# Order of GpSimd's weight splits around the attention pairs, and one VectorE operation for the low halves of h

## What was changed

GpSimd's program is put in another order. In swa and mla the third gate tile (index 2) is no longer split at the end of a pair, behind its load, but at the beginning of the next pair; in swa that is behind the split of the next query tile, and between swa and mla it is behind the stage boundary. In the last mla pair each fox tile is split as soon as the gate tile whose high part shares its place is done, so that the third fox tile is now split before the boundary too. In both norms ScalarE no longer writes the shifted h back; VectorE adds the shift and subtracts the rounded part in one operation.

```diff
--- before.py
+++ after.py
@@ -1162,9 +1162,8 @@
                 for k in range(KT):
                     act.wait_ge(stream_scaled.sem, stream_scaled.at(stage, layer, 0, k + 1))
                     shift = modT[:, b + k:b + k + 1]
-                    fn((hH if stage == "norm1" else h_parts[0])[:, k, :], hT[:, k, :], ACT.Identity, bias=shift)
-                    last = fn(hT[:, k, :], hT[:, k, :], ACT.Identity, bias=shift)
-                    last.then_inc(h_hi_done, 1)
+                    fn((hH if stage == "norm1" else h_parts[0])[:, k, :], hT[:, k, :], ACT.Identity, bias=shift
+                       ).then_inc(h_hi_done, 1)
                 leave(act)
 
             def square(stage, layer, step, n, parts, slot):
@@ -1501,8 +1500,10 @@
                             pool.sem_inc(held, 1)
                             nc.gpsimd.dma_start(z_dram[:, ds((step * STEP_GATES + (first + i)) * T, T)], mixT[:, i % 2, :]
                                                 ).then_inc(z_stored[i].sem, 16)
-                            if more:
+                            if more and i < 2:
                                 split_gate(where, step + 1, i)
+                            if where == "mla" and not more:
+                                split_tile("fox", 0, i)
 
                     if stage == "norm1":
                         for i in range(STEP_GATES):
@@ -1512,23 +1513,24 @@
                         for n in range(1, 7):
                             split_tile("shared", 0, n)
                     if stage == "swa":
-                        for i in range(STEP_GATES):
+                        for i in range(2):
                             split_gate("swa", 0, i)
                         with pool.Fori(0, PAIRS - 1) as step:
                             split_tile("swa", step, 0)
+                            split_gate("swa", step, 2)
                             pass_gates("swa", step, 0, True)
 
                         pool.sem_inc(tile_high.sem, 1)
                         pool.sem_inc(tile_split.sem, 1)
+                        split_gate("swa", PAIRS - 1, 2)
                         pass_gates("swa", PAIRS - 1, 0, True)
                     if stage == "mla":
                         with pool.Fori(0, PAIRS - 1) as step:
+                            split_gate("mla", step, 2)
                             pass_gates("mla", step, PAIRS * STEP_GATES, True)
+                        split_gate("mla", PAIRS - 1, 2)
                         pass_gates("mla", PAIRS - 1, PAIRS * STEP_GATES, False)
-                        for n in range(2):
-                            split_tile("fox", 0, n)
                     if stage == "fox":
-                        split_tile("fox", 0, 2)
                         with pool.Fori(1, PAIRS) as step:
                             for n in range(3):
                                 split_tile("fox", step, n)
@@ -1621,14 +1623,14 @@
                     for k in range(KT):
                         dve.wait_ge(h_hi_done, layer * (2 * KT) + (k + 1))
                         dve.sem_inc(held, 1)
-                        tt(hL[:, k, :], hT[:, k, :], hH[:, k, :].bitcast(F32), ALU.subtract)
+                        stt(hL[:, k, :], hT[:, k, :], modT[:, k:k + 1], hH[:, k, :].bitcast(F32), ALU.add, ALU.subtract)
                 else:
                     for k in range(KT):
 
                         dve.wait_ge(h_hi_done, layer * (2 * KT) + (KT + k + 1))
                         dve.sem_inc(held, 1)
-                        tt(h_parts[1][:, k, :], hT[:, k, :], h_parts[0][:, k, :].bitcast(F32), ALU.subtract
-                           ).then_inc(h_lo_done, 1)
+                        stt(h_parts[1][:, k, :], hT[:, k, :], modT[:, 3 * KT + k:3 * KT + k + 1], h_parts[0][:, k, :].bitcast(F32),
+                            ALU.add, ALU.subtract).then_inc(h_lo_done, 1)
                 leave(dve)
 
             def gain_and_rms(stage, layer, step, u):
```

## The computation

```python
def rmsnorm(x, g):
    x32 = x.astype(jnp.float32)
    y = x32 * lax.rsqrt(jnp.mean(x32 * x32, axis=-1, keepdims=True) + EPS)
    return (y * g.astype(jnp.float32)).astype(x.dtype)

def hybrid_mixer(h, w_in, b_gate, ...):
    proj = h @ w_in
    (a_q, a_k, a_v, m_cq, m_ckv, m_kr, f_q, f_k, f_v, f_f, gate_cols) = jnp.split(proj, cuts, axis=-1)
    ...
    o_a = swa_attention(qa, ka, va, swa_sink)
    ...
    o_b = swept_attention(qb, kb, vb, (MLA_NOPE + MLA_ROPE) ** -0.5, frame_causal=False)
    ...
    o_c = swept_attention(qf, kf, vf, FOX_HEAD_DIM ** -0.5, frame_causal=True, log_f_cum=log_f_cum)
    ...
    gates = jax.nn.sigmoid(gate_cols + b_gate).reshape(bsz, seq, N_BRANCH, D_MODEL)
    y = gates[:, :, 0] * (branches[0] @ w_branch[0])
    for i in range(1, N_BRANCH):
        y = y + gates[:, :, i] * (branches[i] @ w_branch[i])
    return y @ w_out

def reference(x, c, ...):
    for l in range(DEPTH):
        mod = (cond @ w_ada[l] + b_ada[l])[:, None, :]
        sh1, sc1, g1, sh2, sc2, g2 = jnp.split(mod, 6, axis=-1)
        h = rmsnorm(x, norm1_g[l]) * (1.0 + sc1) + sh1
        x = x + g1 * hybrid_mixer(h, ...)
        h = rmsnorm(x, norm2_g[l]) * (1.0 + sc2) + sh2
        x = x + g2 * peer_ffn(h, ...)
    return x
```

## The kernel as it stood

| | before |
|---|---|
| time, median of 3 | 4214.59 us |
| profiled execution's own time | 4205.63 us |
| its span | 4204.0 us |
| TensorE matmul busy | 3787.5 us (90%) |
| VectorE busy | 2675.1 us (64%) |
| ScalarE busy | 1523.2 us (36%) |
| GpSimd busy | 1555.2 us (37%) |
| mean granted TensorE clock | 0.955 |

### Its profile

The page is one execution under the profiler, slowest core; times in us unless marked ns, Lnnn a source line. Parts: engine busy times, 40 slices in busy tenths (PEclk is TensorE's granted clock), DMA queues, the critical chain, the costliest instruction groups (busy, mean ns, idle before and its releaser), DMA issues.

```text
span 4204.0 us, 61993 instructions
## 1 busy us (share of the span) xinstructions
PE 3787.5 (90%) x18366; PEld 3080.8 (73%) x18366; DVE 2675.1 (64%) x5116; ACT 1523.2 (36%) x2444; POOL 1555.2 (37%) x1068
## 2 busy tenths in 40 slices
PE   4777989989999999999957788898899999999998
PEld 3554665479999998888835446653899999988887
DVE  4453334156899868888744433331478998688886
ACT  3224433143444443333332243431334444433332
POOL 2331230045876662222123322300458766622221
PEclk8898989999999999999978989999999999999999
DMA  4341112234779899999633311122347799999995
GB/s 177 120 155 40 63 49 89 83 113 146 247 261 390 343 385 377 356 351 352 228 137 138 137 48 58 53 95 78 118 146 253 280 376 357 388 367 350 356 352 216
DMA packets 340966, 906.72 MB, mean 216 GB/s; under 512 B 28704, under 2 KB 160032, under 8 KB 337312
## 3 DMA queue, kind: packets, MB, share of 16 engines
q1 hardware_dynamic: 215824, 495.33, 33.5%
q0 software_dynamic: 84480, 306.22, 19.6%
q10 hardware_dynamic: 40464, 102.78, 6.3%
HBM read 788.87 MB, written 115.34 MB: 215 GB/s over the span
## 4 chain that ended last, share of the span: by engine, by line
PE 63%; DVE 16%; issue 10%; DMA 3%; POOL 3%; ACT 3%; POOLq 1%; DVEq 0%; ACTq 0%; SPq 0%; PEldq 0%
PE bank L712 16%; PE bank L714 15%; PE bank L713 15%; PE bank L723 8%; DVE arena L2045 3%; PE bank L872 2%; PE bank L843 2%; DVE gathered_rows L1954 2%; DVE arena L2051 2%; DVE arena L1994 1%; PE bank L786 1%; POOL u_lo L1541 1%; DMA W<-stream 1%; PE banks4and L858 1%; DVE arena L1991 1%
## 5 line engine op out<-in xcount | busy, mean ns | idle before, releaser
L1541 POOL TENSOR_TENSOR u_lo<-W,u_hi 128x1024 fp32r<-128x1024 f32 x272 | 689.6, 2537 | 831.9 <-ACT u_hi L1323 829.8
L712 PE MATMUL bank<-h_hi,u_hi 128*128 128x384 f32 (+1 forms) x2176 | 758.5, 349 | 48.9 <-POOL u_lo L1541 48.9
L713 PE MATMUL bank<-h_lo,u_hi 128*128 128x384 f32 (+1 forms) x2176 | 739.3, 340 | 0.0
L714 PE MATMUL bank<-h_hi,u_lo 128*128 128x384 f32 (+1 forms) x2176 | 738.9, 340 | 0.0
L712 PE MATMUL bank<-u_hi,a_hi 128*128 128x512 f32 x1536 | 598.4, 390 | 5.7 <-issue 5.7
L713 PE MATMUL bank<-u_lo,a_hi 128*128 128x512 f32 x1536 | 598.2, 389 | 0.0
L714 PE MATMUL bank<-u_hi,a_lo 128*128 128x512 f32 x1536 | 598.0, 389 | 0.0
L1406 ACT ACTIVATE u_hi<-W 128x1024 fp32r<-128x1024 f32 x256 | 271.7, 1061 | 650.4 <-PE bank L714 624.0
L712 PEld LDWEIGHTS bank<-h_hi,u_hi 128*128 128x128 f32 x2176 | 412.8, 190 | 60.1 <-issue 38.5
L2091 DVE TENSOR_TENSOR u_lo<-W,u_hi 128x1024 fp32r<-128x1024 f32 x256 | 313.5, 1224 | 164.0 <-ACT u_hi L1406 163.8
L713 PEld LDWEIGHTS bank<-h_lo,u_hi 128*128 128x128 f32 x2176 | 412.5, 190 | 5.5
(11 more groups left out here) (210 smaller groups left out, 6336.5 us busy)
## 6 DMA issues: line engine op xcount, KB each, us to landing
W<-tab_u SPq DMA_DIRECT2D x256, 512.0 KB, 4.3
W<-tab_v SPq DMA_DIRECT2D x256, 512.0 KB, 6.2
W<-stream SPq DMA_DIRECT2D x206, 512.0 KB, 4.6
act_scratch<-act_out ACTq DMA_DIRECT2D x256, 192.0 KB, 4.3
route_scratch<-arena ACTq DMA_DIRECT2D x24, 2048.0 KB, 11.5
act_in<-act_scratch SPq DMA_DIRECT2D x64, 768.0 KB, 6.7
g_cur<-route_scratch SPq DMA_DIRECT2D x64, 768.0 KB, 10.7
gate_raw<-gate_tiles POOLq DMA_DIRECT2D x48, 512.0 KB, 3.7
```

The costliest lines, as they stand in the source:

```text
L712: mm(out, w[0], a[0], start=first, stop=False)
L713: mm(out, w[0], a[1], start=False, stop=False)
L714: return mm(out, w[1], a[0], start=False, stop=last)
L1541: nc.gpsimd.tensor_tensor(u_parts[1][:, b, :], raw, u_parts[0][:, b, :].bitcast(F32), ALU.subtract).then_inc(col_lo.sem, 1)
```

## Measured

The kernel now needs 1.1% less time.

| | before | after |
|---|---|---|
| time, median | 4209.34 us (4 runs, 4202.56 to 4216.42) | 4162.7 us (4 runs, 4159.23 to 4164.67) |
| ratio | | 0.9887, 95% interval 0.9868 to 0.9905 |
| span of the profiled execution | 4204.0 us | 4160.5 us |
| mean granted TensorE clock | 0.955 | 0.959 |

What follows compares the result with a forecast made beforehand. The prediction took hand-overs between engines, not one engine, as the mixer's bound. Per layer 22 + 6.7 + 3.5 + 1.4 = 33.6 us, two layers 67, gave 4214.6 - 67 = 4148; it predicted 4150 us, 8 in 10 between 4130 and 4175.

Steps and rivals of the forecast that it cites:

- 4167 us without the clock's part: Whole kernel: the time forecast if TensorE's clock gains nothing from the shorter pauses; about 4167 us.
- The pause: Swa pair boundaries, two a layer: with the query tile split first, TensorE starts its query products about 7.6 us earlier.
- The clock: Behind the swa pair-boundary pause: 24 query matmuls each 0.20 us faster at the higher clock, 4.8 us more a boundary.
- The other half of the step: Swa pair boundaries: with a pause of about 1.1 us TensorE's clock should stay up.
- Swa to mla: Stage boundary: the third gate's split, ending at 316.0 and holding all engines until 318.32, leaves the path; 6.7 us.
- Mla to fox: Stage boundary: of two splits of 3.5 us before it, one remains behind the last gate; gain 3.5 us.
- The norms: Both norms: without waits for ScalarE's operations VectorE works back to back, about 0.7 us less each, 1.4 a layer.
- the way to no gain: Earlier queries meet the pair's next waits, shifted pauses lower TensorE's clock elsewhere: 4216 us; chance of within 0.3%: 0.03.

## Afterwards

### Why the prediction held, and which of its terms were off

The changed kernel took 4162.7 us, inside the forecast 4130 to 4175 us and 13 us above the likeliest value of 4150. The direction and the main mechanism, waits at the hand-overs that a new order of GpSimd's work takes away, were right. The sum of 67 us was too large, as 46.6 were measured. That the time came out closer than the gain is partly luck: the forecast took its 67 us from 4214.6 us, the median of the first three runs, and with a fourth run that median is 4209.3, from which the same sum gives 4142 us. The forecast's 4167 us without the clock's part also does not follow from its terms: without the clock they are 15.2 + 6.7 + 3.5 + 1.4 = 26.8 us a layer, which gives 4161 us.

**Main cause.** TensorE no longer waits at the pair boundaries of the sliding-window stage while GpSimd waits for a gate tile, splits it and only then splits the query tile. TensorE's wait ahead of the 24 query products fell from 8.69 to 1.92 us at the first such boundary, and four such waits had taken 34.0 us in all and take 7.6 now. With this new order alone the kernel took 4183.46 us against 4207.82, 24.4 us less; with everything else of the change but this order it took 4194.9 us, 12.9 less. So this order carries the larger part.

**The pause: 7.6 us forecast, 6.8 measured.** The forecast took the cast of the query tile at its usual 1.04 us. It took 1.75 to 1.82 at all four boundaries, where it now runs beside a VectorE operation that reads two tensors from SBUF. The Trainium skill, in "SBUF — State Buffer", section "Who interferes with whom", states that a VectorE instruction with two SBUF inputs contends with a GpSimd instruction that reads SBUF; the cast's 1.76 us, beside a VectorE operation that had begun 0.36 us ahead of it, agrees.

**The clock: 4.8 us a boundary forecast, about 2.2 measured.** The step that failed is the count: the forecast took all 24 query products behind the long pause as slow. In the trace before, 13 of them are slow at the first boundary and 9 at the second (spaced 0.43 us at a granted clock of 0.50), and the rest run at 1.00 (0.23 us): 2.6 and 1.8 us. With 34 throw-away products put into the pause of the kernel before, and GpSimd's order unchanged, all 24 ran at full speed, and the kernel took 4198.7 us against 4207.8, 9.1 less (4.6 to 12.6), some 2.3 a boundary. The Trainium skill, in "TensorE: Matmul & The Clock Gate", section "What's actually happening", has two states, 1.2 GHz idle and 2.4 GHz busy; the granted 0.50 and 1.00 agree.

The other half of the step, that a short pause keeps the clock up, held at all four boundaries of the changed kernel but is no rule. With the new order in the sliding-window stage alone the pause was as short (1.94 us), and still 9 of the 24 ran slowly at the first boundary of each layer, 1.6 us each. Pause and clock together, the two boundaries of the changed kernel gave 17.9 us together in the first layer and 18.1 in the second, where 22 were forecast.

**Swa to mla: 6.7 us forecast, 4.2 measured (pause from 10.37 to 6.13).** The forecast had GpSimd's end-of-stage signal follow its last instruction by the same 2.2 us as behind a split. With a load and a store just issued it came 4.7 us behind them. With both moved behind the boundary GpSimd's signal was off the path, the pause fell to 1.15 us, and the kernel took 4151.0 us. Why the signal comes later behind transfers stays open.

**Mla to fox: 3.5 us forecast, 3.5 measured** (pause from 10.06 to 6.58).

**The norms: 1.4 us a layer forecast, about 0.3 measured.** The second norm got 0.84 us shorter, but the first 0.5 us longer (GpSimd's first operation behind it came at 60.76 instead of 60.26 us). The forecast took 0.7 us for both, as if the first norm also waited for ScalarE. There VectorE's eight subtractions had already run back to back (4.89 us), and the fused operation, 0.74 us against 0.68 each, only made them longer (5.38 us).

**What the sum left out.** The terms as measured are 18.0 + 4.2 + 3.5 + 0.3 = 26.0 us a layer, 52 in two, while the spans differ by 43.5. The 8.5 us between were given back, nearly all in the first layer: the lead was 18.0 us at its experts' first cast (859.06 against 841.09 us), and the rest of the kernel added 25.5. In its first sliding-window pair a lead of 0.3 us turned into a lag of 2.4: the third gate tile's split by GpSimd now runs beside VectorE's preparation of that pair (TensorE's wait for VectorE's copy of the queries grew from 2.8 to 4.0 us), and the lower clock lasts longer. In the second layer the same pair lost nothing, so the new order does not always cost this. In the last one 2.7 us went (TensorE granted 0.50 for 5 us in which it had 1.00), in fox 2.3 us (0.85 us less busy in one stretch of 3 us, then 0.52 granted in the next, where it had 1.00). Over the whole kernel TensorE's busy time, which a lower clock lengthens, fell by only 2.3 us, so most of the clock's gain at the pair boundaries seems to have gone this way. The forecast had named such shifts only as the way to no gain, large enough to cancel all; they exist, at about a sixth of the gain. What decides where the clock falls after an upstream change is left open; here the same work was at the higher level in one run and at the lower in the other.

### What to carry to other kernels

When one engine serves several consumers in program order, put the work that somebody waits for ahead of work that must itself wait for a transfer: here that one exchange shortened four waits from 34.0 to 7.6 us, and the kernel by 24.4. Price the clock's part of a pause from the matmuls behind it, by counting those that really run at the lower level, and do not count on a short pause to keep it up: behind 1.9 us it fell at three of twelve boundaries. An engine that has just issued transfers may signal the end of a stage late; a transfer that the next stage can issue is better left to it.

### What was not expected

- GpSimd's signal at a stage's end came 4.7 us behind freshly issued transfers and 2.2 us behind a split. With those transfers moved behind the boundary TensorE restarted 1.15 us behind its last product, and its four next products took 1.96 us instead of 3.75.
- Moving GpSimd's splits lengthened VectorE's small operations: a 128x128 scaling took 2.25 us beside a split, 0.29 without.
- 34 useless products in a pause made the kernel 9.1 us faster (4.6 to 12.6), through the clock: the pause itself changed by 0.4 us at most.
- Behind the same pause of 1.9 us, and granted 1.00 up to it, TensorE ran 24 products at full speed in the changed kernel, and 9 of them at the lower clock with only the sliding-window order changed.
- In one stretch of 3 us of the fox stage the same work was granted 1.00 in the kernel before and 0.51 with only the order in the sliding-window stage changed, though fox's own code was untouched; 2.4 us of the lead went there and in the 3 us ahead of it, in which TensorE was busy for 1.49 us instead of 2.42.
